# A decoder layer on eight cores: fewer table columns loaded, one table written by memsets, and GpSimd's loads issued behind the sixth weight chunk

## The chip, the cores and the metric

The kernel runs on the 8 cores of one Trainium2 chip, as one program per core with no exchange between the cores. Each core has a matrix engine (PE), a vector engine (DVE), a scalar engine (ACT), a general engine (GpSimd, POOL in the profile) and a queue engine (SyncE, SP) that mostly issues transfers; 16 DMA engines per core carry the transfers of all of them. The metric is the device time in microseconds (us) of the slowest core; lower is better.

## The reference

One inference step of a decoder layer for a prompt of 256 tokens and for eight decoding sequences of 8 new tokens each, in float32. It comes down to this:

```
mod  = silu(c) @ w_ada + b_ada                  # six vectors: shift, scale, gate, twice
u    = x * (1 + scale1) + shift1
q, k, v, f, qr, kr, vr, gr, gA, gB = split(u @ w_in)
oA   = forgetting_attention(q, k, v, log_sigmoid(f + b_f), paged cache_k, cache_v, cache_logf)
S, oR = retention(rope(qr), rope(kr), vr, state)
        # cross part: (q @ S) * g_h ** (t + 1), with g_h = 1 - 2 ** (-5 - h)
oB   = group_norm(oR, eps) * silu(gr)
x    = LN(ALPHA * x + gate1 * ((sigmoid(gA) * (oA @ w_pa) + sigmoid(gB) * (oB @ w_pb)) @ w_o))
a, b = split((x * (1 + scale2) + shift2) @ w_up)
x    = LN(ALPHA * x + gate2 * ((gelu(causal_conv3(a)) * b) @ w_down))
```

The weights are what is large: 696 chunks of 512 KB for each core.

## The kernel before, in words

Every core computes 42 rows: 32 prompt tokens of its own, 2 tokens ahead of them, and the 8 new tokens of its own decoding sequence (`R = 42`). It reads all weights by itself. The host lays them out as one stream of chunks `w[n]`, each 128 partitions by 1024 float32 (4 KB per partition), in the order in which they are used.

SP loads the chunks in that order into 13 slots (`RAW = 13`; 17 behind the attention part). A load is one `sp.dma_start` (line 502); for chunk 13 and later, SP first waits until the chunk that last held the slot has been used (`chunk_used`, semaphore `used`, raised by PE). Beside the stream SP issues: the vector `c` first of all, the identity (128 columns of the table `consts`) behind chunk 0, the activations `x` behind chunk 15, and the rest of `consts` and the table `few` behind chunk 33.

`SCHEDULE` is one list, written by `schedule()`, of everything that happens at and between chunks. Each engine's program walks this list and picks its own jobs: PE the products of a chunk (line 1130) and the small products of the heads, ACT the copies out of PSUM, DVE sums and residuals, POOL the scaling of `x` (`u_f32`), the rotary step (`rope`), copies and the convolution. So the order on each engine is fixed, and only semaphores tie the engines together.

The stream begins with `ada` groups (8 chunks each, weights for `mod`). The small products start at the 41st chunk with the first head's tiles `ka`, `va`, `kr`, `vr`. Those chunks are first split by ACT and DVE into a high and a low part (`w_hi`, `w_lo`), and take three products each. Eight heads of attention and retention are woven between chunks of `ada`, `gr`, `ga`, `gb`; behind them come `pa`, `pb`, `o`, and the 11 rounds of `a`, `b`, `down`.

The names that the change touches:

- `consts` (128 rows, 2341 columns) holds the columns `ident` (128), `eps` (1), `up_to`, `after`, `decay`, `cross` (336), `k_weight`, `state_decay`, `rope`. `cross` is read by DVE once for each half of the heads (`q_cross`), and is 0 for the prompt's columns and a power of the head's decay for the 8 new tokens.
- `few` (84 rows, 1302 columns) holds `sum` (42), `sum_ext` (44), `ident_ada` (4), `mask` (522, read in 42 rows), `new_up_to` (10), `head` (336), `sum_f` (8), `new_decay` (336), the last four read in at most 16 rows. `sum_ext` is loaded a second time, straight from memory into a tile of its own, by POOL.
- POOL begins with nine loads, lines 535 to 543: `b_ada`, `pages`, `row_no`, `ln`, `w_f`, `b_f`, `state`, `w_conv`, `s_conv`, together 794 KB. Then come its memsets, a wait for `page_rows` (DVE makes it from `pages` and `row_no`) and two gathers of `lf_past` (line 556). The gathers of `k_past` and `v_past` stand later, behind the last `u_own`.
- Who waits for these loads: DVE for `b_ada` before the first `mod`; ACT and DVE for all six `late_in` loads where `f_hl` is made (`u_own`, 0); PE for `lf_past` in `key_bias`.

Of the kernel before, what the change touches and what calls it, by code (L numbers as in the profile page):

```python
# [244 lines left out]
def build(nc, a):  # L245
# [137 lines left out]
    with ctx:  # L383
# [35 lines left out]
        sq_made, o_rstd, ob_step, ob_made = (sem(n) for n in ("sq_made", "o_rstd", "ob_step", "ob_made"))  # L419
        m_made, sum_ext_cleared, sum_ext_in = (sem(n) for n in ("m_made", "sum_ext_cleared", "sum_ext_in"))  # L420
        added_free = [sem("added_free0"), sem("added_free1")]
        heads_zero, heads_made, bias_hi_made = sem("heads_zero"), sem("heads_made"), sem("bias_hi_made")
        expand_step, gate1_made, ln_factors, gate2_made = (
            sem(n) for n in ("expand_step", "gate1_made", "ln_factors", "gate2_made"))
# [55 lines left out]
        def chunk_used(eng, n):  # L480
            eng.wait_ge(used, n + 1)
# [12 lines left out]
        @block.sync  # L494
        def _(sp):
            def load(n):

                if GROWN <= n < GROWN + MORE:
                    is_b_taken(sp, "attend", H - 1)
                elif n >= RAW:  # L500
                    chunk_used(sp, LEAVES[n])
                sp.dma_start(raw[SLOT[n]][:], a["w"][n, :, :]).then_inc(landed[SLOT[n]], 16)  # L502

            sp.dma_start(c_raw[:], a["c"]).then_inc(c_in, 16)
            for n in range(RAW):
                load(n)
                if n == 0:
                    sp.dma_start(c_("ident"), a["consts"][:, 0:P]).then_inc(ident_in, 16)
            for n in range(RAW, CHUNKS):
                load(n)  # L510
                if n == RAW + 2:
                    sp.dma_start(x[:], a["x"]).then_inc(x_in, 16)
                if n == RAW + 20:
                    sp.dma_start(consts[:, P:], a["consts"][:, P:]).then_inc(consts_in, 16)
                    sp.dma_start(few[:], a["few"]).then_inc(few_in, 16)

            is_b_taken(sp, "ret_out", H - 1)
            sp.dma_start(a["ret_prompt"].rearrange("h p d -> p h d"), state_p[:]).then_inc(kept_out, 16)
            is_b_taken(sp, "ret_state", H - 1)
            sp.dma_start(a["ret_sample"], state[:]).then_inc(kept_out, 16)  # L520
            sp.wait_ge(own_kept, 2 * H)
            sp.dma_start(a["kv_new"], kv_own[:]).then_inc(kept_out, 16)
            sp.wait_ge(lf_ready, 1)
            sp.dma_start(a["lf"], lf[:]).then_inc(kept_out, 16)
            sp.wait_ge(conv_kept, 2 * NFF)
            sp.dma_start(a["conv"], conv_out[:]).then_inc(out_done, 16)
            for s, made in ((Y_DVE, y_made), (Y_POOL, y_made_2)):
                sp.wait_ge(made, 1)
                sp.dma_start(a["y"][:, s, :], r[:, s, :]).then_inc(out_done, 16)
            sp.wait_ge(kept_out, 4 * 16)  # L530
            sp.wait_ge(out_done, 3 * 16)

        @block.gpsimd
        def _(pool):
            pool.dma_start(b_ada[:], a["b_ada"]).then_inc(small_in, 16)
            pool.dma_start(pages[:], a["pages"].partition_broadcast(P)).then_inc(idx_in, 16)
            pool.dma_start(row_no[:], a["row_no"]).then_inc(idx_in, 16)
            pool.dma_start(ln[:], a["ln"]).then_inc(late_in, 16)
            pool.dma_start(w_f[:], a["w_f"]).then_inc(late_in, 16)
            pool.dma_start(b_f[:], a["b_f"].partition_broadcast(P)).then_inc(late_in, 16)  # L540
            pool.dma_start(state[:], a["state"]).then_inc(late_in, 16)
            pool.dma_start(w_conv[:], a["w_conv"]).then_inc(late_in, 16)
            pool.dma_start(s_conv[:], a["s_conv"]).then_inc(late_in, 16)
            nc.gpsimd.memset(c_silu_of[:, KD * 2:], 0.0).then_inc(cleared, 1)
            for t, used_columns in ((rows, KD * R), (oa, H * R), (ob, H * R)):
                nc.gpsimd.memset(t[:, used_columns:], 0.0).then_inc(cleared, 1)
# [3 lines left out]
                nc.gpsimd.memset(t[:].bitcast(F32), 0.0).then_inc(heads_zero, 1)  # L550
            for t, value in ((ones, 1.0), (mean, 1.0 / P), (ln_mean, 1.0 / D)):
                nc.gpsimd.memset(t[:], value).then_inc(ones_made, 1)
            pool.wait_ge(idx_made, 1)
            settle(pool)
            for g in range(NPG):
                pool.indirect_dma_start(lf_past[:, g, :], None, a["cache_lf"],
                                        bass.IndirectOffsetOnAxis(page_rows[:, g:g + 1], 0)).then_inc(lf_past_in, 16)

            def own_columns(dst, src):
                nc.gpsimd.tensor_copy(dst[:, :, 0:OWN], src[:, :, 0:OWN])  # L560
# [10 lines left out]
            for e in SCHEDULE:  # L571
# [14 lines left out]
                elif what == "u_own":  # L586
# [4 lines left out]
                    if g == 3:  # L591

                        pool.wait_ge(u_own_made, 4)
                        pool.wait_ge(u_lo_made, 4)
                        settle(pool)
                        for t, name in ((k_past, "cache_k"), (v_past, "cache_v")):
                            for n in range(NPG):
                                pool.indirect_dma_start(t[:, n, :], None, a[name],
                                                        bass.IndirectOffsetOnAxis(page_rows[:, n:n + 1], 0)
                                                        ).then_inc(pages_in, 16)  # L600

                        pool.wait_ge(consts_in, 16)
                        pool.wait_ge(ident_in, 16)
                        pool.wait_ge(ones_made, 3)
                        tt(center[:], c_("ident"), mean[:], ALU.subtract).then_inc(center_made, 1)
                        own_columns(rope_own, c_("rope").rearrange("p (n t) -> p n t", n=2)).then_inc(rope_own_made, 1)
# [9 lines left out]
                elif what == "rope":  # L616
                    h = e[2]
                    t = tile["kr"][h % 2]
                    pool.wait_ge(tile_read, TILE_NO["kr", h] + 1)
                    pool.wait_ge(consts_in, 16)  # L620
                    tt(t[:], t[:], c_("rope", n=T), ALU.mult).then_inc(rope_step, 1)
                    tt(k_swap[:], k_swap[:], c_("rope", first=T, n=T), ALU.mult).then_inc(rope_step, 1)
                    pool.wait_ge(rope_step, 2 * h + 2)
# [101 lines left out]
        def _(act):  # L725
# [14 lines left out]
            for e in SCHEDULE:  # L740
# [124 lines left out]
                elif what == "attend":  # L865
                    h = e[1]
                    is_b_written(act, "attend", h)
                    copy(oa[:, h * R:h * R + R], WORK_B[:, 0:R]).then_inc(b_taken, 1)
                elif what == "center":
                    is_a_written(act, "center", 0)  # L870
                    nc.scalar.activation(o_sq[:], WORK_A[:, 0:H * R].rearrange("p (h t) -> p h t", h=H),
                                         ACT.Square).then_inc(sq_made, 1)
                elif what == "variance":
                    is_b_written(act, "variance", 0)
                    nc.scalar.activation(o_sq[:], WORK_B[:, 0:H * R].rearrange("p (h t) -> p h t", h=H), ACT.Sqrt,
                                         bias=c_("eps")).then_inc(b_taken, 1)
                elif what == "norm_part":
                    norm, g = e[1:]
                    s = slice(GB * g, GB * g + GB)
                    act.wait_ge(shifted, 4 * norm + g + 1)  # L880
                    nc.scalar.activation(sq[:, s, :], r[:, s, :], ACT.Square).then_inc(squared, 1)
                elif what == "norm_std":
                    act.wait_ge(var_made, e[1] + 1)
                    nc.scalar.activation(rstd[:], rstd[:], ACT.Sqrt, bias=c_("eps")).then_inc(deviation, 1)

        @block.vector
        def _(dve):
# [23 lines left out]
            dve.wait_ge(small_in, 16)  # L911
            for m in (KD, 4 * KD):
                nc.vector.tensor_scalar(b_ada[:, m:m + KD], b_ada[:, m:m + KD], 1.0, None, ALU.add).then_inc(bias_one, 1)
            dve.wait_ge(idx_in, 32)
            nc.vector.scalar_tensor_tensor(out=page_rows[:], in0=pages[:], scalar=float(PAGE), in1=row_no[:],
                                           op0=ALU.mult, op1=ALU.add).then_inc(idx_made, 1)
            nc.vector.memset(f_z[:], 0.0).then_inc(f_zero, 1)

            for e in SCHEDULE:
# [59 lines left out]
                elif what == "u_parts":  # L979
                    g = e[1]  # L980
                    s = slice(4 * g, 4 * g + 4)
                    dve.wait_ge(u_hi_made, g + 1)
                    tt(u_lo[:, s, :], x[:, s, :], u_hi[:, s, :].bitcast(F32), ALU.subtract).then_inc(u_lo_made, 1)
                elif what == "use3" and e[1] == "qr":
                    g = e[2]
                    s = slice(4 * g, 4 * g + 4)
                    dve.wait_ge(q_roped, g + 1)
                    tt(q_cross[:, s, :], q_ret[:, s, :], c_("cross", first=4 * g * R, n=4 * R).rearrange(
                        "p (h t) -> p h t", h=4), ALU.mult).then_inc(q_cross_made, 1)
                elif what == "use2" and e[1] == "gr":  # L990
# [16 lines left out]
                    tt(f_parts[:, :, H:2 * H], w_f[:], f_parts[:, :, 0:H].bitcast(F32), ALU.subtract  # L1007
                       ).then_inc(f_lo_made, 1)
                elif what == "key_bias":
                    dve.wait_ge(few_in, 16)  # L1010
                    dve.wait_ge(heads_zero, 2)
                    for first in (0, 32):
                        nc.vector.tensor_copy(heads[first:first + H, 0:H * R], c_("head", H)).then_inc(heads_made, 1)
# [114 lines left out]
        def _(pe):  # L1128
# [113 lines left out]
            for e in SCHEDULE:  # L1242
# [23 lines left out]
                    ins.then_inc(a_written, 1)  # L1266
                elif what == "logits_turned":
                    is_a_taken(pe, "logits", 0)
                    pe.wait_ge(consts_in, 16)
                    pe.wait_ge(few_in, 16)  # L1270
                    for c in range(3):
                        n = P if c < 2 else NEW
                        ins = mm(WORK_B[0:n, c * H:(c + 1) * H], f_rows[:, c * P:c * P + n], c_("sum_f", 2 * H),
# [268 lines left out]
```

## Time and profile before

| | |
|---|---|
| median of 3 runs | 1163.61 us (1162.56 to 1164.56) |
| profiled execution, device time | 1161.43 us |
| span of its slowest core (core 7) | 1159.6 us |
| PE, DVE, ACT, POOL busy on core 7 | 81%, 16%, 16%, 12% of the span |
| moved on core 7 | 374.32 MB, mean 323 GB/s |

The span runs from a core's first instruction to its last; the profiled execution's device time is 1.83 us longer. The device time is that of the slowest core. A core's DMA share is the mean busy share of its 16 DMA engines; it can come out a little above 1 in a short stretch, since a packet is counted from its start to its end and packets of two queues overlap.

### The profile page before, as it was taken

What the parts mean: (1) busy time and instruction counts of PE and PEld (TensorE: products, weight loads), DVE (VectorE), ACT (ScalarE), POOL (GpSimd) and SP (SyncE); (2) the same over time, 40 slices, a digit from 0 to 9 for tenths busy, and PEclk for the clock granted to TensorE, in tenths of its full rate; (3) what the DMA queues carried; (4) which work ended last, traced back from release to release, by engine and by line L of the source; (5) the groups of instructions that cost most, each with busy time, mean ns of one, the idle gap of its engine ahead of it and who ended that gap; (6) DMA issues with size and microseconds to landing.
All of it is one profiled execution on the core that took longest, in us unless ns stands there. A gap on an engine that the chain in (4) does not pass through costs nothing.

```text
span 1159.6 us, 12208 instructions; the slowest of 8 cores (1152.3 to 1159.6 us)
## 1 busy us (share of the span) xinstructions
PE 939.1 (81%) x4926; PEld 414.3 (36%) x4926; DVE 184.6 (16%) x370; ACT 180.4 (16%) x357; POOL 139.2 (12%) x275
## 2 busy tenths in 40 slices
PE   5557769999999999999998778777677767777775
PEld 0116136665566566767652112121111111111112
DVE  0001112222223232333221103000000000000003
ACT  0001122332223222323221001100000000000001
POOL 3110221010101010101112000211011001110111
PEclk9888999999999999999999999999999999999999
DMA  8999999999999999999999999999999999999995
GB/s 256 334 323 334 331 328 313 331 325 327 341 323 328 336 310 321 318 320 296 329 328 329 334 328 339 322 337 330 330 333 332 328 335 331 326 338 328 329 337 194
DMA packets 103976, 374.32 MB, mean 323 GB/s; under 512 B 11938, under 2 KB 13518, under 8 KB 103666
## 3 DMA queue, kind: packets, MB, share of 16 engines
q1 hardware_dynamic: 102802, 370.62, 97.1%
q0 software_dynamic: 1120, 2.93, 0.9%
q8 instruction: 39, 0.64, 0.2%
q14 instruction: 15, 0.12, 0.0%
HBM read 371.67 MB, written 1.84 MB: 322 GB/s over the span
## 4 chain that ended last, share of the span: by engine, by line
DMA 57%; PE 40%; DVE 1%; ACT 1%; SPq 0%; issue 0%; POOL 0%; POOLq 0%; DVEq 0%; ACTq 0%
DMA raw<-in_w 57%; PE bank L1130 37%; PE bank L1239 1%; PE bank L1136 1%; DVE w_lo L889 0%; SPq L502 0%; ACT w_hi L727 0%; PE bank L1331 0%; DVE r L889 0%; DVE added L942 0%; ACT k_swap L727 0%; POOL r L569 0%; POOLq L383 0%; ACT q_swap L727 0%; DVE r L973 0%
## 5 line engine op out<-in xcount | busy, mean ns | idle before, releaser
L1130 PE MATMUL bank<-raw,rows 128*64 128x512 f32 x1152 | 299.0, 615 | 80.6 <-DMA raw<-in_w 78.6
L1130 PE MATMUL bank<-raw,c_silu_of 128*32 128x512 f32 x768 | 158.0, 626 | 49.3 <-DMA raw<-in_w 47.8
L1130 PE MATMUL bank<-u_lo,w_hi 128*128 128x266 f32 x512 | 155.1, 303 | 15.5 <-DVE w_lo L889 15.5
L1130 PEld LDWEIGHTS bank<-raw,rows 128*64 128x64 f32 x1152 | 63.1, 136 | 264.6 <-DMA raw<-in_w 194.0
L1130 PE MATMUL bank<-u_hi,w_lo 128*128 128x266 f32 x512 | 149.6, 292 | 0.0
L1130 PE MATMUL bank<-u_hi,w_hi 128*128 128x266 f32 x512 | 149.4, 292 | 0.0
L1130 PE MATMUL bank<-raw,hidden 128*64 128x512 f32 x352 | 96.1, 626 | 38.6 <-DMA raw<-in_w 37.6
L727 ACT ACTIVATE row_buf<-bank 128x512 f32<-128x512 f32 x76 | 45.3, 595 | 511.0 <-PE bank L1130 510.9
L1130 PEld LDWEIGHTS bank<-u_lo,w_hi 128*128 128x128 f32 x512 | 100.0, 195 | 57.9 <-issue 50.9
L889 DVE TENSOR_TENSOR w_lo<-raw,w_hi 128x1024 fp32r<-128x1024 f32 x64 | 82.1, 1294 | 219.5 <-ACT w_hi L727 219.5
L942 DVE TENSOR_REDUCE added<-bank 128x168 f32<-128x336 f32 x41 | 20.8, 507 | 520.2 <-PE bank L1239 520.2
L1130 PEld LDWEIGHTS bank<-u_hi,w_hi 128*128 128x128 f32 x512 | 100.1, 195 | 0.0
L1130 PEld LDWEIGHTS bank<-u_hi,w_lo 128*128 128x128 f32 x512 | 99.8, 195 | 0.0
L727 ACT ACTIVATE w_hi<-raw 128x1024 fp32r<-128x1024 f32 x64 | 66.8, 1051 | 43.6 <-DMA raw<-in_w 43.5
L1130 PEld LDWEIGHTS bank<-raw,c_silu_of 128*32 128x32 f32 x768 | 25.4, 110 | 127.8 <-DMA raw<-in_w 81.8
L1130 PEld LDWEIGHTS bank<-raw,hidden 128*64 128x64 f32 x352 | 18.2, 136 | 107.7 <-DMA raw<-in_w 89.2
L1130 PE MATMUL bank<-raw,merged 128*64 128x512 f32 x128 | 34.5, 617 | 14.0 <-DMA raw<-in_w 13.6
L707 POOL COPY a_ext<-s_conv 128x8 f32<-128x8 f32 x11 | 2.1, 191 | 351.7 <-ACTq L820 351.7
L1239 PE MATMUL bank<-consts,row_buf 128*128 128x128 f32 x260 | 42.6, 287 | 1.6 <-ACT row_buf L727 1.4
L1239 PEld LDWEIGHTS bank<-consts,row_buf 128*128 128x128 f32 x260 | 28.2, 142 | 39.6 <-issue 33.6
L641 POOL TENSOR_SCALAR probs<-probs,smx 42x522 f32<-42x522 f32 x8 | 12.7, 1592 | 196.3 <-DVE smx L1069 196.3
L584 POOL TENSOR_SCALAR x<-x,mod 128x258 f32<-128x258 f32 (+1 forms) x32 | 14.0, 456 | 82.0 <-DVE mod L889 82.0
(225 smaller groups left out, 506.1 us busy)
## 6 DMA issues: line engine op xcount, KB each, us to landing
raw<-in_w SPq DMA_DIRECT2D x696, 512.0 KB, 18.3
x<-in_x SPq DMA_DIRECT2D x1, 2128.0 KB, 24.7
consts<-in_consts SPq DMA_DIRECT2D x1, 1106.5 KB, 23.1
state<-in_state POOLq DMA_DIRECT2D x1, 512.0 KB, 11.0
out_ret_prompt<-state_p SPq DMA_DIRECT2D x1, 512.0 KB, 14.7
out_ret_sample<-state SPq DMA_DIRECT2D x1, 512.0 KB, 14.3
few<-in_few SPq DMA_DIRECT2D x1, 427.2 KB
out_kv_new<-kv_own SPq DMA_DIRECT2D x1, 336.0 KB, 3.6
```

Of the source, the lines that this page charges most:

```text
L584: nc.gpsimd.tensor_scalar(x[:, k, s:t], x[:, k, s:t], mod[:, KD + k, col:col + 1], mod[:, k, col:col + 1], ALU.mult, ALU.add).then_inc(u_f ...
L641: nc.gpsimd.tensor_scalar(probs[:], probs[:], smx[:, 5:6], None, ALU.mult).then_inc(probs_made, 1)
L707: nc.gpsimd.tensor_copy(a_ext[q][:, :, QP:QP + 2], s_conv[:, k, :]).then_inc(hist, 1)
L727: return nc.scalar.activation(out, in_, ACT.Copy, scale=scale)
L889: return nc.vector.tensor_tensor(out, in0, in1, op)
L942: nc.vector.tensor_reduce(both[:], halves, AX.X, ALU.add).then_inc(turn_is_read(unit), 1)
L1130: return nc.tensor.matmul(out, lhsT, rhs, start=start, stop=stop, skip_group_check=True)
L1136: ins = nc.tensor.transpose(out[0:m, c * P:(c + 1) * P], src[:, c * P:c * P + m], c_("ident"))
L1239: ins = nc.tensor.transpose(TURN[n % 2][:, b * P:(b + 1) * P], block, c_("ident"))
```

## The change

Five edits.

1. SP loads `ident` behind chunk 2 in place of chunk 0, and loads `b_ada`, which POOL loaded first of all, right behind it.
2. The rest of `consts` comes in two pieces, 1312 and 564 columns wide, which leave out `eps` and `cross`. POOL writes `eps` with one memset, and `cross` with one for the zeros and 64 of a single column each.
3. `few` comes in two pieces: 42 rows of `mask`, and 16 rows of what follows it. The first 90 columns are no longer loaded.
4. POOL's memsets come first. Its eight other loads stand behind a wait for six used chunks (`chunk_used(pool, 5)`).
5. The gathers of `lf_past` stand ahead of those of `k_past`, behind the last `u_own`. DVE makes `page_rows` at the first `u_parts`.

Waits that are new: POOL for six used chunks, ACT for `eps_made`, DVE for `cross_made` before `q_cross`.

```diff
             for n in range(RAW):
                 load(n)
-                if n == 0:
+                if n == 2:
                     sp.dma_start(c_("ident"), a["consts"][:, 0:P]).then_inc(ident_in, 16)
+                    sp.dma_start(b_ada[:], a["b_ada"]).then_inc(small_in, 16)
...
                 if n == RAW + 20:
-                    sp.dma_start(consts[:, P:], a["consts"][:, P:]).then_inc(consts_in, 16)
-                    sp.dma_start(few[:], a["few"]).then_inc(few_in, 16)
+                    cross_at, eps_end = CONST["cross"][0], CONST["eps"][0] + 1
+                    for first, end in ((eps_end, cross_at), (cross_at + H * R, N_CONST)):
+                        sp.dma_start(consts[:, first:end], a["consts"][:, first:end]).then_inc(consts_in, 16)
+                    mask_at, rest_at = FEW["mask"][0], FEW["new_up_to"][0]
+                    for rows_of_few, first, end in ((R, mask_at, rest_at), (2 * H, rest_at, N_FEW)):
+                        sp.dma_start(few[0:rows_of_few, first:end], a["few"][0:rows_of_few, first:end]
+                                     ).then_inc(few_in, 16)
...
-            pool.dma_start(b_ada[:], a["b_ada"]).then_inc(small_in, 16)
-            pool.dma_start(pages[:], a["pages"].partition_broadcast(P)).then_inc(idx_in, 16)
...
-            pool.dma_start(s_conv[:], a["s_conv"]).then_inc(late_in, 16)
             nc.gpsimd.memset(c_silu_of[:, KD * 2:], 0.0).then_inc(cleared, 1)
...
-            pool.wait_ge(idx_made, 1)
-            settle(pool)
-            for g in range(NPG):
-                pool.indirect_dma_start(lf_past[:, g, :], None, a["cache_lf"],
-                                        bass.IndirectOffsetOnAxis(page_rows[:, g:g + 1], 0)).then_inc(lf_past_in, 16)
+            nc.gpsimd.memset(c_("eps"), EPS).then_inc(eps_made, 1)
+            cross = c_("cross").rearrange("p (h t) -> p h t", h=H)
+            nc.gpsimd.memset(cross[:, :, 0:QP], 0.0).then_inc(cross_made, 1)
+            for h in range(H):
+                for t in range(TS):
+                    power = (1.0 - 2.0 ** (-5.0 - h)) ** (t + 1.0)
+                    nc.gpsimd.memset(cross[:, h, QP + t:QP + t + 1], power).then_inc(cross_made, 1)
+            chunk_used(pool, 5)
+            pool.dma_start(pages[:], a["pages"].partition_broadcast(P)).then_inc(idx_in, 16)
...
+            pool.dma_start(s_conv[:], a["s_conv"]).then_inc(late_in, 16)
...
                         pool.wait_ge(u_own_made, 4)
                         pool.wait_ge(u_lo_made, 4)
+                        pool.wait_ge(idx_made, 1)
                         settle(pool)
+                        for n in range(NPG):
+                            pool.indirect_dma_start(lf_past[:, n, :], None, a["cache_lf"],
+                                                    bass.IndirectOffsetOnAxis(page_rows[:, n:n + 1], 0)
+                                                    ).then_inc(lf_past_in, 16)
...
-                        pool.wait_ge(consts_in, 16)
+                        pool.wait_ge(consts_in, 32)
```

POOL's instructions at the start of its program, before: the nine loads, then the first memsets.

```order
L535 DMA b_ada<-in_b_ada 128x96
L536 DMA pages<-in_pages 128x2
L537 DMA row_no<-in_row_no 128x2
L538 DMA ln<-in_ln 128x64
L539 DMA w_f<-in_w_f 128x128
L540 DMA b_f<-in_b_f 128x8
L541 DMA state<-in_state 128x1024
L542 DMA w_conv<-in_w_conv 128x176
L543 DMA s_conv<-in_s_conv 128x88
L544 MEMSET c_silu_of 128x32
```

The same engine in the changed program, from the last of the memsets that it had before. The three rows of `consts` are `eps`, the zeros of `cross` and its 64 columns; the wait for six used chunks stands between them and the loads.

```order
L550 MEMSET ln_mean 128x128
L551 MEMSET consts 128x1
L553 MEMSET consts 128x8x34
L557 MEMSET consts 128x1 x64
L559 DMA pages<-in_pages 128x2
L560 DMA row_no<-in_row_no 128x2
L561 DMA ln<-in_ln 128x64
L562 DMA w_f<-in_w_f 128x128
L563 DMA b_f<-in_b_f 128x8
L564 DMA state<-in_state 128x1024
L565 DMA w_conv<-in_w_conv 128x176
L566 DMA s_conv<-in_s_conv 128x88
```

So what POOL issued first it now issues behind 66 small memsets and a wait on PE; `b_ada` has left its queue.

SP's queue from its first transfer, before (`raw` with a number is a slot of the weight chunks):

```order
L504 DMA c_raw<-in_c 128x32
L502 DMA raw_49<-in_w 128x1024
L508 DMA consts<-in_consts 128x128
L502 DMA raw_50<-in_w 128x1024
L502 DMA raw_51<-in_w 128x1024
L502 DMA raw_52<-in_w 128x1024
```

And in the changed program:

```order
L505 DMA c_raw<-in_c 128x32
L503 DMA raw_49<-in_w 128x1024
L503 DMA raw_50<-in_w 128x1024
L503 DMA raw_51<-in_w 128x1024
L509 DMA consts<-in_consts 128x128
L510 DMA b_ada<-in_b_ada 128x96
L503 DMA raw_52<-in_w 128x1024
```

Two chunks have moved ahead of the identity, and `b_ada` stands ahead of the fourth chunk.

POOL at the end of the last `u_own`, in the changed program; before, the row of `lf_past` is not there, and the others stand in the same order.

```order
L569 COPY rows<-x 128x4x32
L570 COPY rows<-x 128x4x10
L607 DMA lf_past<-in_cache_lf,page_rows 128x8 x2
L612 DMA k_past<-in_cache_k,page_rows 128x1024 x2
L612 DMA v_past<-in_cache_v,page_rows 128x1024 x2
L578 TENSOR_TENSOR center<-consts,mean 128x128
```

Two gathers have been put ahead of the four that were there.

## Rows read from the trace of the kernel before

**Rows 1.** The page's DMA queues: packets, MB, share of 16 engines' span.
```profile
q1 hardware_dynamic: 102802, 370.62, 97.1%
q0 software_dynamic: 1120, 2.93, 0.9%
```

**Rows 2.** SP's waits over the span: us in total, times, longest us.
```profile
SPq L502 <- PE bank L1130: 711.7, 541, 6.9
```

**Rows 3.** The chain that ended last, core 7: start us, us, what.
```profile
126.00 44.22 DMA raw<-in_w x2
...
215.37 17.32 PE bank L1130 x101
...
616.39 17.61 DMA raw<-in_w
```

**Rows 4.** Windows of core 7: busy us of each engine (instructions), PEclk, DMA share, GB/s.
```profile
2.00:4.00 2.00, 0.00 (x0) 0.00 (x0) 0.84 (x3) 0.26 (x2) 2.00 (x5) 1.00 0.54 50
...
10.00:12.00 2.00, 1.92 (x4) 0.18 (x4) 0.19 (x2) 0.00 (x0) 0.72 (x1) 1.00 0.76 106
...
300.00:500.00 200.00, 195.91 (x1298) 128.47 (x1296) 59.60 (x101) 56.35 (x108) 26.54 (x32) 1.00 0.99 324
...
800.00:1000.00 200.00, 143.32 (x567) 33.50 (x567) 4.20 (x10) 10.14 (x26) 16.17 (x45) 0.99 1.00 333
```

**Rows 5.** Spans of three of the eight cores.
```profile
core 2: 1152.3 us, clock 0.972
...
core 6: 1155.7 us, clock 0.978
core 7: 1159.6 us, clock 0.980
```

**Rows 6.** DMA from 0 to 20 us, of cores 2, 6 and 7 in turn.
```profile
DMA packets 2013, 5.47 MB, mean 273 GB/s; under 512 B 547, under 2 KB 691, under 8 KB 2013
...
DMA packets 1891, 5.03 MB, mean 251 GB/s; under 512 B 533, under 2 KB 677, under 8 KB 1891
...
DMA packets 1736, 4.47 MB, mean 223 GB/s; under 512 B 514, under 2 KB 658, under 8 KB 1736
```

**Rows 7.** POOL's queue: 0 to 20 us (cores 7, 2), then core 7 150 to 160, 615 to 635.
```profile
q0 software_dynamic: 480, 0.82, 25.4%
...
q0 software_dynamic: 480, 0.82, 17.4%
...
q0 software_dynamic: 402, 1.50, 39.9%
...
q0 software_dynamic: 64, 0.01, 0.5%
```

**Rows 8.** DMA issues of core 7: KB each, median us to landing.
```profile
consts<-in_consts SPq DMA_DIRECT2D x1, 1106.5 KB, 23.1
...
s_conv<-in_s_conv POOLq DMA_DIRECT2D x1, 44.0 KB, 13.2
```

**Rows 9.** Timeline of core 7: start us, us, instruction, idle before and releaser.
```profile
0.33 0.10 POOL L1517 MEMSET const-bfloat16-1.0<- 128x1 bf16 x1
...
5.75 0.53 POOL L543 DMA_DIRECT2D s_conv<-in_s_conv  x1
...
21.24 1.05 PE L1130 MATMUL bank<-raw,c_silu_of 128*32 128x512 f32 x4 [0.17 <-DMA raw<-in_w]
...
55.69 0.29 ACT L727 ACTIVATE f_hl<-w_f 128x128 fp32r<-128x128 f32 x1
```

**Rows 10.** Tiles `lf_past` and `k_past`, core 7: ns min/median/max, first and last start us.
```profile
L1130 PE MATMUL bank<-consts,lf_past x4: 270/272/273, 193.4 to 193.8; 128*8 128x128 f32 x4
L556 POOL DMA_INDIRECT lf_past<-in_cache_lf,page_rows x2: 981/1018/1056, 11.3 to 12.6; - x2
...
L1130 PE MATMUL bank<-k_past,q_fox x16: 379/379/379, 218.1 to 595.9; 128*42 128x256 f32 x16
L598 POOL DMA_INDIRECT k_past<-in_cache_k,page_rows x2: 966/980/995, 146.2 to 147.5; - x2
```

More of the change, by code:

```diff
@@ L421, in build @@
         added_free = [sem("added_free0"), sem("added_free1")]
+        eps_made, cross_made = sem("eps_made"), sem("cross_made")
         heads_zero, heads_made, bias_hi_made = sem("heads_zero"), sem("heads_made"), sem("bias_hi_made")
@@ L534, in _ @@
         def _(pool):
-            pool.dma_start(b_ada[:], a["b_ada"]).then_inc(small_in, 16)
-            pool.dma_start(pages[:], a["pages"].partition_broadcast(P)).then_inc(idx_in, 16)
[L537 to L542, printed above, removed]
-            pool.dma_start(s_conv[:], a["s_conv"]).then_inc(late_in, 16)
             nc.gpsimd.memset(c_silu_of[:, KD * 2:], 0.0).then_inc(cleared, 1)
@@ L552, in _ @@
                 nc.gpsimd.memset(t[:], value).then_inc(ones_made, 1)
-            pool.wait_ge(idx_made, 1)
-            settle(pool)
-            for g in range(NPG):
-                pool.indirect_dma_start(lf_past[:, g, :], None, a["cache_lf"],
-                                        bass.IndirectOffsetOnAxis(page_rows[:, g:g + 1], 0)).then_inc(lf_past_in, 16)
+            nc.gpsimd.memset(c_("eps"), EPS).then_inc(eps_made, 1)
[7 more added lines that the diff above has]
+            pool.dma_start(pages[:], a["pages"].partition_broadcast(P)).then_inc(idx_in, 16)
+            pool.dma_start(row_no[:], a["row_no"]).then_inc(idx_in, 16)
+            pool.dma_start(ln[:], a["ln"]).then_inc(late_in, 16)
+            pool.dma_start(w_f[:], a["w_f"]).then_inc(late_in, 16)
+            pool.dma_start(b_f[:], a["b_f"].partition_broadcast(P)).then_inc(late_in, 16)
+            pool.dma_start(state[:], a["state"]).then_inc(late_in, 16)
+            pool.dma_start(w_conv[:], a["w_conv"]).then_inc(late_in, 16)
+            pool.dma_start(s_conv[:], a["s_conv"]).then_inc(late_in, 16)
             def own_columns(dst, src):
@@ L619, in _ @@
                     pool.wait_ge(tile_read, TILE_NO["kr", h] + 1)
-                    pool.wait_ge(consts_in, 16)
+                    pool.wait_ge(consts_in, 32)
                     tt(t[:], t[:], c_("rope", n=T), ALU.mult).then_inc(rope_step, 1)
@@ L874, in _ @@
                     is_b_written(act, "variance", 0)
+                    act.wait_ge(eps_made, 1)
                     nc.scalar.activation(o_sq[:], WORK_B[:, 0:H * R].rearrange("p (h t) -> p h t", h=H), ACT.Sqrt,
@@ L913, in _ @@
                 nc.vector.tensor_scalar(b_ada[:, m:m + KD], b_ada[:, m:m + KD], 1.0, None, ALU.add).then_inc(bias_one, 1)
-            dve.wait_ge(idx_in, 32)
-            nc.vector.scalar_tensor_tensor(out=page_rows[:], in0=pages[:], scalar=float(PAGE), in1=row_no[:],
-                                           op0=ALU.mult, op1=ALU.add).then_inc(idx_made, 1)
             nc.vector.memset(f_z[:], 0.0).then_inc(f_zero, 1)
@@ L981, in _ @@
                     s = slice(4 * g, 4 * g + 4)
+                    if g == 0:
+                        dve.wait_ge(idx_in, 32)
+                        nc.vector.scalar_tensor_tensor(out=page_rows[:], in0=pages[:], scalar=float(PAGE),
+                                                       in1=row_no[:], op0=ALU.mult, op1=ALU.add
+                                                       ).then_inc(idx_made, 1)
                     dve.wait_ge(u_hi_made, g + 1)
@@ L987, in _ @@
                     dve.wait_ge(q_roped, g + 1)
+                    dve.wait_ge(cross_made, 1 + H * TS)
                     tt(q_cross[:, s, :], q_ret[:, s, :], c_("cross", first=4 * g * R, n=4 * R).rearrange(
@@ L1009, in _ @@
                 elif what == "key_bias":
-                    dve.wait_ge(few_in, 16)
+                    dve.wait_ge(few_in, 32)
                     dve.wait_ge(heads_zero, 2)
@@ L1268, in _ @@
                     is_a_taken(pe, "logits", 0)
-                    pe.wait_ge(consts_in, 16)
-                    pe.wait_ge(few_in, 16)
+                    pe.wait_ge(consts_in, 32)
+                    pe.wait_ge(few_in, 32)
                     for c in range(3):
```

## The prediction

> **What bounds the kernel now.** I read the DMA queues first. SP's queue holds the 16 DMA engines for 97.1% of the span and POOL's for 0.9% [rows 1]: there is hardly a stretch without transfers. The waits of SP say the same from the other side: it waits 711.7 us in 541 pieces for PE to use a chunk [rows 2], so it is never late in asking, and a chunk is requested as soon as a slot is free. The chain then shows three parts [rows 3]. Up to about 170 us it runs through the loads of chunks (44.22 us of it at 126.00). From there to 616 us it runs through PE's products (17.32 us at 215.37 is one of some dozens of such pieces). From 616.39 us it runs through loads again, to the tail. The windows give the rates: 333 GB/s where the loads bound (800 to 1000 us), 324 GB/s at a share of 0.99 in the middle, with PE busy 195.91 of 200 us [rows 4].
>
> For this change it matters that all of its edits but one lie before 170 us. There, transfers bound. What they gain shifts the start of PE's long stretch, that one shifts the last stretch, and nothing between has room to take it back. The one edit that lies later, the gathers at 146 us, moves bytes by position and not in number.
>
> The front is the part that runs badly. In its first 20 us core 7 moves 4.47 MB [rows 6]; at 333 GB/s it would be 6.7 MB, so 6.6 us are lost there. About 3 us are the ramp: from 2 to 4 us it moves 50 GB/s at a share of 0.54. But from 10 to 12 us, long past the ramp, it moves 106 GB/s at a share of 0.76 [rows 4]. The cores differ in just this: core 2 moves 5.47 MB in 20 us and core 6 5.03 MB [rows 6], and their spans are 7.3 and 3.9 us shorter than core 7's [rows 5].
>
> **Fewer bytes.** `consts` loses 337 columns over 128 partitions, 337 x 128 x 4 = 172.5 KB (thousands of bytes) of a transfer of 1106.5 KB [rows 8]. `few` was 84 x 1302 x 4 = 437.5 KB and becomes 42 x 522 x 4 + 16 x 690 x 4 = 131.9 KB, so it loses 305.6 KB. Together 0.478 MB; at 333 GB/s [rows 4] that is **1.44 us**. Two more transfers are issued by SP, but SP has time to spare [rows 2]. From below, the saved rows would be worth nothing if the engines were waiting for slots; they aren't here, before 170 us. The sum by bytes is 1.44 us.
>
> The Trainium skill ("DMA: Bandwidth & Descriptors", why a DMA increments its semaphore by 16) says that SP's transfers run on the largest number of engines up to 16 that divides the slowest dimension. By that rule the 84 rows of `few` sat on 14 engines, 6 rows of 5.2 KB each, against an even share of 27.3 KB per engine. As an estimate from that page and the rate above, the saving would be 1.6 us and not 1.44 us. No row here shows single engines.
>
> **The front without POOL's loads.** POOL's queue takes 25.4% of the first 20 us on core 7, which is 5.1 us of all 16 engines, and 17.4% or 3.5 us on core 2, for 0.82 MB [rows 7]. What should they cost? Between 150 and 160 us that queue carries 4 KB rows: 1.50 MB for 39.9% of 10 us, 2.66 us per MB [rows 7]. At that price `state` (0.52 MB, also 4 KB rows) costs 1.4 us. The rest, 0.30 MB in rows of 8 to 704 bytes, then costs 5.1 - 1.4 = 3.7 us on core 7 and 2.1 us on core 2. In steady flow small rows were cheaper: the two loads of `sum_ext`, 84 rows of 176 bytes, lie in the stretch from 615 to 635 us and take 0.5% of it, 0.1 us [rows 7]. Scaled to the 1280 small rows (eight loads of 128 and 256 gathered ones) that is 1.5 us.
>
> So moving them out of the front gains between nothing (the price sticks to the rows) and 3.7 - 1.5 = 2.2 us (they cost what `sum_ext` cost). I take the middle, **1.1 us**, since 176-byte rows are fewer per packet than those here and core 2 stands between the two. The idle share that comes with them, 0.24 of the 2 us from 10 to 12 [rows 4], is 0.5 us; I take 0.3 us of it. The ramp stays: chunk 0 has the same place, and the 64 KB of the identity give way to another chunk.
>
> **What is hidden.** The 66 memsets are single columns, like the 0.10 us ones at the start [rows 9]: at most 6.6 us, while POOL would wait anyway. Its wait ends when the sixth chunk is used, before at 21.24 + 1.05 = 22.3 us [rows 9]; six chunks are 3.1 MB, so it can't be before about 13 us. Behind the wait stand all of POOL's later jobs; the first is the copy of `x`. The eight loads take 8 x 0.53 = 4.2 us to issue [rows 9] and the last landed 13.2 us after its issue [rows 8]: 22.3 + 4.2 + 13.2 = 39.7 us, against 55.69 us, where ACT first needs them [rows 9]. That is 16 us of cover; without it ACT would stand, and behind it the copies of PE's rows.
>
> The two gathers cost POOL 1.0 us each at 146 us. The first read of `k_past` is at 218.1 us, 70 us behind its issue, and `lf_past` is read at 193.4 us, 47 us after the new place [rows 10]. Both are free; so are the new waits for `eps` and `cross`: both are made by memsets ahead of the wait, and read only behind the first tiles.
>
> **Sum.** 1.44 + 1.1 + 0.3 = 2.8 us. The profiled execution took 1161.43 us (a span of 1159.6 us and 1.83 us around it), and would take 1158.6 us. It lies 2.2 us below the median of 1163.61 us; from the median the same step gives **1160.8 us**, 0.24% less.
>
> **Rivals.**
>
> *Only the bytes count.* What POOL no longer moves at 5 us it moves at 22 us on the same engines, and the price of a small row is its own. For it: shares add up to the full engines in both places. Against it: the cores differ by up to 1.6 us in what the same packets took [rows 7]. It gives 1163.61 - 1.44 = 1162.2 us. The Trainium skill has this as a rule ("DMA: Bandwidth & Descriptors", issuing engines are not separate DMA queues): transfers of all issuers share the same 16 engines, so spreading or moving them saves only issue time. That the two queues' shares at 150 to 160 us come with an undiminished stream is in line with it. Chance 0.25.
>
> *The whole front comes back.* If core 7 moved 333 GB/s from 4 us on, it would have 5.3 MB by 20 us, 0.86 MB more than now, 2.6 us. Spans fall faster than that with the bytes of the front: 7.3 us for 1.00 MB on core 2, 3.9 us for 0.56 MB on core 6 [rows 5, 6], about 7 us per MB, which would be 6.0 us. With the bytes saved this is 4.0 to 7.4 us less: 1159.6 to 1156.2 us. Chance 0.20.
>
> *Nothing arrives.* PE's long middle stretch, 195.91 of 200 us busy [rows 4], sets its own pace, and its start is tied to something that does not move (the activations, the scaling of `x`). Then the time stays at 1163.6 us. Against it: the chain enters that stretch from a load [rows 3]. Chance 0.10.
>
> *Slower: the small rows are dearer in full flow.* At the front they use engines that are partly idle (shares 0.54 and 0.76 [rows 4]). At 22 us the stream is complete, and each engine must alternate between 4 KB packets and packets of small rows, right where `x` is on its way. If they cost twice the 3.7 us, the time is 1163.61 - 1.44 + 3.7 = 1165.9 us. It turns slower than before once their price exceeds 3.7 + 1.44 = 5.1 us, and would be told from no change above 7.5 us. Chance 0.10.
>
> **How the numbers follow.** My forecast has 0.35, with a range of its own from 1159.8 to 1162.1 us (the small rows' price at either bound). About 0.2%, or 2.3 us, is what can be told from no change here. The forecast lies just beyond it, with some three quarters of its chance (0.26), the whole front adds 0.20 and the bytes alone 0.05: faster 0.51. Slower is most of the last rival, 0.08. The rest, 0.41, is the same. The range reaches into both outer cases: 1157.3 to 1164.8 us.
>
> **What would show it.** DMA from 0 to 20 us above 5.0 MB on the slowest core, with POOL's queue near nothing before 14 us, and the hole at 10 to 12 us gone. POOL's queue behind about 15 us with less than 3.7 us for its small loads. 373.84 MB moved in all. No wait of ACT for the late loads, none of PE for `lf_past`. I am wrong if POOL's queue takes as much engine time in its new place as before, or if the front is as slow with the chunks alone.

## The result, and the profile after

The changed kernel takes 1161.34 us (median of 38 runs, 1159.16 us at the lowest) against 1163.31 us for the kernel before in as many runs beside it. The ratio is 0.9983, with a 95% interval from 0.9978 to 0.9988: 2.0 us less, of 1.4 to 2.6 us. The forecast was 2.8 us less. The gain is there, 0.8 us smaller than forecast, and just inside what I had called no telling difference (0.2%): to that outcome I had given 0.41, to a larger gain 0.51.

Two measures are used below. The ratio compares times, which are those of the slowest of eight cores. Finer is the mean span: the mean over the eight cores of a run, then over the runs, set against the kernel before on the same chip; it is given as a difference in us with its 95% interval. Runs disturbed by a low clock on one die lengthened a few intervals of the ratio; the mean spans leave out every run over 0.5% above the fastest of its kernel.

The page after, DMA queues, columns as in [rows 1]:

```profile
q1 hardware_dynamic: 103080, 370.19, 96.5%
q0 software_dynamic: 1088, 2.89, 1.0%
...
DMA packets 104223, 373.85 MB, mean 322 GB/s; under 512 B 12098, under 2 KB 13678, under 8 KB 104040
```

The page before had 374.32 MB, so the 0.478 MB are gone. SP's queue fell by 0.6% of the span, but POOL's did not fall: 1.0% for 2.89 MB on core 6 against 0.9% for 2.93 MB on core 7 in [rows 1], though it no longer carries `b_ada`.

The front did change as described. These are cores 6 (the slowest), 1 and 0 of the profiled execution, from 0 to 20 us, columns as in [rows 6]:

```profile
DMA packets 1767, 5.03 MB, mean 252 GB/s; under 512 B 443, under 2 KB 571, under 8 KB 1766
DMA packets 1842, 5.30 MB, mean 265 GB/s; under 512 B 453, under 2 KB 581, under 8 KB 1841
DMA packets 1791, 5.12 MB, mean 256 GB/s; under 512 B 446, under 2 KB 574, under 8 KB 1790
```

Every core moves 5.03 MB or more, where before it was 4.36 to 5.47 MB, 4.47 MB on the slowest [rows 6]; the mean of the eight rose from 4.79 to 5.15 MB. The hole at 10 to 12 us is gone. But look at core 6 a little later, in the windows (columns as in [rows 4]), and at what POOL's queue does there:

```profile
10.00:12.00 2.00, 2.00 (x8) 0.36 (x8) 0.00 (x0) 0.00 (x0) 0.00 (x0) 1.00 1.05 365
...
24.00:26.00 2.00, 2.00 (x12) 0.56 (x8) 0.36 (x2) 0.00 (x0) 0.00 (x0) 1.00 1.35 262
26.00:28.00 2.00, 0.15 (x2) 0.00 (x0) 0.00 (x0) 0.00 (x0) 0.00 (x0) 1.00 0.59 111
```

```profile
q0 software_dynamic: 78, 0.09, 79.5%
q1 hardware_dynamic: 119, 0.43, 55.2%
...
q0 software_dynamic: 37, 0.09, 35.7%
q1 hardware_dynamic: 37, 0.13, 23.1%
```

The first pair of the second fence is 24 to 26 us, the second 26 to 28 us. This is the hole of 10 to 12 us of the kernel before (106 GB/s at a share of 0.76, [rows 4]), moved with the loads: 78 packets of POOL's queue carry 0.09 MB and take 79.5% of 2 us of 16 engines, 326 ns each. Packets of the two queues overlap there (the shares sum to 1.35), so this is how long the packets lasted and not what the stream lost; it still moved 262 GB/s, and the loss shows in the next window, with 111 GB/s. On seven of the eight cores the lowest window of 2 us between 20 and 30 us moves 106 to 243 GB/s; core 0 has no such hole.

By 60 us the two kernels stand level. POOL's queue from 0 to 60 us on cores 6, 1 and 0, first before, then after:

```profile
q0 software_dynamic: 480, 0.82, 7.5%
...
q0 software_dynamic: 480, 0.82, 7.5%
...
q0 software_dynamic: 480, 0.82, 8.3%
```

```profile
q0 software_dynamic: 384, 0.76, 7.3%
...
q0 software_dynamic: 384, 0.76, 9.4%
...
q0 software_dynamic: 384, 0.76, 3.5%
```

Over the eight cores it is 6.2% on average (3.7 us of all engines), before 7.7% (4.6 us) with `b_ada` and the gathers of `lf_past` in it. For each packet that is the same: 3.7 us for 384 packets is 154 ns of one engine, 4.6 us for 480 packets is 155 ns. All queues together moved 18.27 MB by 60 us, before 18.31 MB.

The covers held. These rows are core 6: POOL's first late load, its last, and ACT's use of them; then the gathers and their reads.

```profile
17.92 0.75 POOL L559 DMA_DIRECT2D pages<-in_pages  x1 [13.02 <-PE bank L1148]
...
21.85 0.54 POOL L566 DMA_DIRECT2D s_conv<-in_s_conv  x1
```

```profile
L741 ACT ACTIVATE f_hl<-w_f x1: 293/293/293, 55.8 to 55.8; 128x128 fp32r<-128x128 f32 x1
...
L1148 PE MATMUL bank<-consts,lf_past x4: 270/272/273, 193.0 to 193.3; 128*8 128x128 f32 x4
L607 POOL DMA_INDIRECT lf_past<-in_cache_lf,page_rows x2: 990/1032/1074, 143.2 to 144.6; - x2
```

POOL waited 13 us for the sixth chunk, used 4 us sooner than on core 7 before, and issued the last load at 21.85 us; it landed 12.8 us later, 21 us ahead of ACT, which took `w_f` at 55.8 us, as before [rows 9]. `lf_past` was asked for at 143.2 us and read at 193.0 us [rows 10 have 193.4].

### The profile page after: what moved, and what is told of

It is laid out like the page before. It is cut to its first block, busy times and chain, and to the rows that moved or that the text cites. A ratio compares the mean times of both kernels' runs of the same rounds, so it can differ in the third digit from the quotient of the medians.

```text
span 1160.9 us, 12279 instructions; the slowest of 8 cores (1152.6 to 1160.9 us)
## 1 busy us (share of the span) xinstructions
PE 939.0 (81%) x4926; PEld 411.8 (35%) x4926; DVE 185.1 (16%) x370; ACT 180.3 (16%) x357; POOL 140.0 (12%) x340
## 3 DMA queue, kind: packets, MB, share of 16 engines
q0 software_dynamic: 1088, 2.89, 1.0%
## 4 chain that ended last, share of the span: by engine, by line
DMA 57%; PE 40%; DVE 1%; SPq 1%; ACT 1%; issue 0%; POOL 0%; POOLq 0%; ACTq 0%; DVEq 0%
DMA raw<-in_w 57%; PE bank L1148 37%; PE bank L1257 2%; PE bank L1154 1%; SPq L503 1%; DVE w_lo L904 0%; PE bank L1349 0%; ACT w_hi L741 0%; DVE r L904 0%; DVE added L954 0%; ACT k_swap L741 0%; POOL r L578 0%; POOLq L383 0%; ACT q_swap L741 0%; DVE r L985 0%
## 5 line engine op out<-in xcount | busy, mean ns | idle before, releaser
L1148 PE MATMUL bank<-raw,rows 128*64 128x512 f32 x1152 | 302.1, 620 | 81.5 <-DMA raw<-in_w 79.8
L945 DVE TENSOR_REDUCE mod<-bank 128x8 f32<-128x32 f32 x24 | 4.5, 187 | 120.6 <-PE bank L1257 120.6
```

Source lines behind the costliest of these rows:

```text
L945: nc.vector.tensor_reduce(mod[:, s, :], strips, AX.X, ALU.add).then_inc(turn_is_read(unit), 1)
L1148: return nc.tensor.matmul(out, lhsT, rhs, start=start, stop=stop, skip_group_check=True)
```

## The experiments

Each table row sets a kernel against the kernel before on the same chip.

| kernel | ratio, 95% interval | mean span, us |
|---|---|---|
| e1_bytes | 0.9966 (0.9954 to 0.9978) | -2.8 ± 0.7 |
| e2_order | 0.9995 (0.9985 to 1.0004) | -0.6 ± 0.5 |
| e3_rows | 0.9972 (0.9959 to 0.9985) | -2.8 ± 0.5 |
| e4_packed | 0.9969 (0.9958 to 0.9981) | -2.8 ± 0.5 |
| e0_change (the change itself) | 0.9983 (0.9959 to 1.0007) | -2.1 ± 0.8 |
| e5_few | 1.0009 (0.9976 to 1.0042) | -1.2 ± 0.7 |
| e6_consts | 0.9988 (0.9979 to 0.9997) | -0.9 ± 0.5 |
| e7_front_packed | 0.9989 (0.9957 to 1.0021) | -3.2 ± 0.7 |
| e8_few84 | 1.0251 (1.0235 to 1.0267) | +26.9 ± 1.9 |
| e9_few80 | 1.0297 (1.0257 to 1.0337) | +25.1 ± 2.5 |
| e10_sp_packed | 0.9973 (0.9962 to 0.9984) | -2.5 ± 0.6 |
| e11_front_packed (e7 again) | 0.9988 (0.9964 to 1.0011) | -2.9 ± 0.5 |

The first four ran on one chip, the next four on a second, the last four on a third. The kernel before took 1164.13, 1160.06 and 1159.08 us there, so times are compared within a chip only. The mean span of e9_few80 rests on two runs, that of e8_few84 on four.

**The change split in two: e1_bytes and e2_order.**

```diff
 # e1_bytes, against the kernel before
-  sp.dma_start(consts[:, P:], ...); sp.dma_start(few[:], ...)
+  consts in two pieces without eps and cross, few in two pieces, as in the change
+  POOL, behind its other memsets: eps, cross (66 memsets)
 # e2_order, against the changed kernel
-  consts in two pieces, few in two pieces, eps and cross by memsets
+  sp.dma_start(consts[:, P:], ...); sp.dma_start(few[:], ...)
```

> The kernel before with the saved bytes alone (edits 2 and 3): consts and few in trimmed pieces, eps and cross by memsets, POOL's nine loads and the identity where they were. Theory A (the whole gain is the bytes): 1.4 to 1.6 us less than before, ratio 0.9987. Theory B (the bytes and the front each gave a part): the same 1.44 us here. Theory C (the front gave it all, the bytes nothing): ratio 1.000.

> The changed kernel with consts and few loaded whole again, so that only the order is changed (edits 1, 4 and 5). Theory A (what POOL's small rows cost goes with them): ratio 1.000, and over the eight cores POOL's queue takes about as much engine time in the first 60 us as before (7.7% there). Theory B (my forecast): 1.4 us less, ratio 0.9988, and POOL's queue at some 5%. Theory C: 2 us less.

The bytes alone gave all of it and more: 0.9966, a mean span 2.8 us shorter, where each theory had them at 1.6 us or less. The order alone gave 0.9995, an interval that holds no change at all; 0.6 us by the mean span, against the 1.4 us of my forecast. POOL's queue took 6.0% of the first 60 us in e2_order and 8.1% in e1_bytes. That lies between the 7.7% of theory A and the 5% of theory B, but `b_ada` and the gathers are carried elsewhere in e2_order; for each packet left in the queue (384 against 480) it is 150 ns, against 155 ns before. The price of a packet stayed, as theory A has it.

That e1_bytes has a lower ratio than the change itself (0.9983, on another chip) raised the question whether the order costs something. So the change was run beside the next three.

**The two tables apart: e0_change, e5_few, e6_consts.**

```diff
 # e5_few, against the kernel before
-  sp.dma_start(few[:], a["few"])
+  few in two pieces (42 rows of mask, 16 rows of the rest)
 # e6_consts, against the kernel before
-  sp.dma_start(consts[:, P:], a["consts"][:, P:])
+  consts in two pieces, eps and cross by memsets
```

> The changed kernel itself, on the same chip as the next three, so that it can be set beside them. It is known at ratio 0.9983. If the order really costs something beside the saved bytes (e1_bytes came out at 0.9966 on another chip), it stays near 0.998; if the two agree, it comes out at 0.9966 to 0.9975 here too. Read by the mean span of the eight cores: the saved bytes alone gave 2.8 us there.

> The kernel before with only few trimmed (42 rows of mask, 16 rows of the rest). By bytes 305.6 KB at 333 GB/s: 0.92 us. If its 84 rows sat on 14 engines only, six rows each: 1.08 us. If few is what is dear beyond its bytes (e1_bytes gained 2.8 us of mean span where the bytes make 1.44 us): 1.8 to 2.3 us.

> The kernel before with only consts trimmed (two pieces without eps and cross, which POOL writes by memsets). By bytes 172.5 KB: 0.52 us. If the rows of 8.8 KB are what is dear: 1.3 to 1.9 us of mean span.

By the mean span `few` gives 1.2 us, `consts` 0.9 us, together 2.0 ± 1.0 us; the whole change gives 2.1 us on the same chip. What is left for the order is 0.0 ± 1.0 us. For `few` this rests on the mean span alone: its ratio, 1.0009, shows no gain, within a wide interval. The 2.8 us of e1_bytes and these 2.0 us lie within each other's intervals. Both single gains are above their bytes (0.92 and 0.52 us), by less than their intervals; it is e1_bytes, at 2.8 ± 0.7 us against 1.44, that stands clear of the bytes.

**What makes POOL's loads dear: e3_rows and e4_packed.**

```diff
 # e3_rows, against the changed kernel
-  pool.dma_start(pages[:], a["pages"].partition_broadcast(P))   # and b_f alike
+  pool.dma_start(pages[:], a["pages"])                           # 128 rows laid out by the host
 # e4_packed, against the changed kernel
-  eight loads: pages, row_no, ln, w_f, b_f, state, w_conv, s_conv
+  pool.dma_start(packed[:], a["packed"])                         # one table, 128 rows of 1504 columns
```

> The changed kernel with pages and b_f laid out by the host as 128 rows, so that no load reads one address 128 times. If those repeated reads make the hole behind 22 us (POOL packets of 0.4 us and more each), the hole is gone, POOL's queue falls from 6.2% of the first 60 us to under 4.5%, and the time is up to 1.5 us below the changed kernel: ratio to before 0.997. If small rows as such cost it, nothing moves: 0.998.

> The changed kernel with POOL's eight late loads packed by the host into one table and loaded by one POOL transfer of 128 rows of about 6 KB, issued at the same place. If small rows or many small transfers make the hole, POOL's queue takes about 2.1 us of engine time for 0.77 MB (2.66 us per MB), 3.5% of the first 60 us, the hole is gone and the ratio to before is 0.9965 to 0.997. If the hole comes from anything else at that moment (the cores of a pair getting in each other's way), it stays and the ratio is 0.998.

POOL's queue from 0 to 60 us, core 0 of e3_rows and of e4_packed:

```profile
q0 software_dynamic: 384, 0.76, 4.3%
...
q0 software_dynamic: 144, 0.77, 4.0%
```

Over the eight cores it is 4.6% in e3_rows and 4.0% in e4_packed, against 5.9 to 6.2% in the three profiles that have the same loads at the same place. In e3_rows nothing is different but that `pages` and `b_f` no longer read one address 128 times; that is worth about 0.9 us of all engines. The hole became shallower but did not go, though the expectation had it gone: the lowest window of 2 us between 20 and 30 us moves 214 to 291 GB/s on the eight cores, against 106 to 243 GB/s on seven cores of the changed kernel. The packed load costs 2.4 us for 0.77 MB, 3.1 us per MB, not far above the 2.66 us per MB of the gathers [rows 7] and the 2.1 us expected. With it the hole is gone (268 GB/s or more on every core), here on core 1 of e4_packed:

```profile
24.00:26.00 2.00, 0.10 (x1) 0.00 (x0) 0.36 (x2) 0.00 (x0) 0.00 (x0) 1.00 1.00 302
26.00:28.00 2.00, 1.05 (x4) 0.14 (x4) 0.00 (x0) 0.00 (x0) 0.00 (x0) 1.00 0.94 327
```

So the small rows made it, the repeated reads a good part of them. The time is another matter. Both kernels stand at 0.997, but so does e1_bytes on the same chip, whose small rows are neither moved nor packed: the mean spans of e1_bytes, e3_rows and e4_packed agree within 0.7 us. That e3_rows and e4_packed beat the changed kernel (0.9983) is not shown by these runs either, as that one ran on another chip.

**The packed load at the front, and on SP: e7_front_packed, e10_sp_packed, e11_front_packed.**

```diff
 # e7_front_packed and e11_front_packed, against e1_bytes
   pool.dma_start(b_ada[:], a["b_ada"])
-  eight loads
+  pool.dma_start(packed[:], a["packed"])
 # e10_sp_packed, against e4_packed
-  chunk_used(pool, 5); pool.dma_start(packed[:], a["packed"])
+  sp.dma_start(packed[:], a["packed"])        # b_ada in it, behind chunk 2
```

> The saved bytes, POOL's loads at the front as before, but the eight behind b_ada packed into one transfer of 128 rows of 6 KB. If small rows are dear wherever they stand, POOL's queue falls from 7.7% of the first 60 us to about 5% and the mean span is 1.5 us below that of e1_bytes, 4 us below before. If the first microseconds are slow whatever is loaded: as e1_bytes, 2.8 us below before.

> The changed kernel with all nine small loads, b_ada too, packed into one table of 128 rows of 6.3 KB and loaded by SP behind chunk 2, so that POOL loads nothing before the gathers. If small rows are the cost, the mean span is as e11_front_packed or up to 0.5 us less, 3.2 to 3.7 us below before. If POOL's queue itself slows the stream (two queues on the same engines), it is 1 us below e11_front_packed.

> e7_front_packed once more, on the same chip as e10_sp_packed: 3.2 us of mean span below before, as there.

Packed at the front, POOL's queue takes 5.2% of the first 60 us in both runs of this kernel (7.7% before, 8.1% in e1_bytes), and by 60 us the cores have moved 18.6 MB, 0.3 MB more than before. The mean span is 3.2 and 2.9 us below before, not the 4 us expected, and so 0.1 to 0.4 us beyond the 2.8 us of e1_bytes, where 1.5 us was expected. Beside the changed kernel on the same chip, e7_front_packed is 1.1 us shorter (± 0.9 us), by its median 1156.78 against 1157.84 us, an interval that only just excludes zero. The traces lean the same way: by 170 us the eight cores of e7_front_packed have moved 0.36 MB more than those of e0_change, 1.1 us at 333 GB/s. But e4_packed is 0.37 MB ahead of e1_bytes at that mark, on one chip too, and its span is no shorter (0.0 ± 0.7 us). So that packing frees the engines is shown; that it shortens the kernel is not settled. On SP's queue the same load brings no more: e10_sp_packed, 2.5 us below before, differs from e11_front_packed by 0.4 ± 0.6 us. With long rows, no effect of the place or the queue can be told.

**What a load of `few` costs: e8_few84, e9_few80.**

```diff
 # SP, at every 12th chunk of the stretch of a, b and down, 16 times
+  sp.wait_ge(few_in, 16 * (again // 12 + 1))
+  sp.dma_start(few[0:84, :], a["few"][0:84, :]).then_inc(few_in, 16)      # e9_few80: 0:80
```

> The kernel before, with few loaded 16 more times (all 84 rows, the same values), one at every 12th chunk of the stretch of a, b and down, where loads bound and few is read no more. 7.00 MB more. If the rows spread evenly over 16 engines: 21.0 us more at 333 GB/s. If 84 rows sit on 14 engines with six rows of 5.2 KB each: 500 KB more on the fullest engine, 24.0 us at a sixteenth of that rate. If such a transfer is dear beyond that: more.

> The same with 80 of the 84 rows, which divide by 16: 6.67 MB more. Both theories give 20.0 us here (five rows on each of 16 engines). The difference to e8_few84 tells them apart: 1.0 us if rows are spread evenly, 4.0 us if 84 rows sit on 14 engines.

The packet counts of the pages of e8_few84 and e9_few80:

```profile
DMA packets 105545, 381.33 MB, mean 321 GB/s; under 512 B 12162, under 2 KB 13742, under 8 KB 105234
```

```profile
DMA packets 105513, 380.99 MB, mean 322 GB/s; under 512 B 12194, under 2 KB 13774, under 8 KB 105202
```

The kernel before had 103976 packets, 11938 of them under 512 B. Sixteen loads of 84 rows added 1569, 98 each: 84 rows and 14 more, and those 14 are the small ones (224 under 512 B in all). Those of 80 rows added 1537, 96 each: 80 rows and 16 small ones (256 in all). That fits a load of 84 rows on 14 engines and one of 80 rows on 16, with one small packet from each engine. It is the rule of the Trainium skill that the prediction weighed ("DMA: Bandwidth & Descriptors", why a DMA increments its semaphore by 16): the trace agrees in the count.

The time does not separate them. A load of 84 rows cost 26.9 / 16 = 1.7 us and one of 80 rows 1.6 us, both dearer than their bytes (1.3 us) and, for 80 rows, than the rule (1.25 us). The difference of 1.8 ± 3.1 us holds both 1.0 and 4.0 us, and the ratios even stand the other way round (1.0251 and 1.0297). The granted clock was lower in these two kernels, 0.95 against 0.98 in the records of the cores, so part of the cost may be PE's and not the transfer's. This stays open. That such a load costs more than its bytes fits the 1.2 us of e5_few, and the cause of the excess is not shown.

## Why the prediction was right in sign, and where it missed

The total came near for the wrong reason. The term for the bytes was too small by 0.6 to 1.4 us, the two terms for the front were too large by about as much, and the errors largely cancelled. That the forecast missed by only 0.8 us is luck.

**Bytes, 1.44 us.** The direction held, the term was too small. The two tables gave 2.0 us (0.9 and 1.2) on one chip and 2.8 us on another. The repeated loads of `few` cost 1.6 to 1.7 us each where the bytes make 1.3 us, at a lower clock. I had the warning that it might be dearer, and left it out of the sum since no row showed single engines; but that estimate, 1.6 us for both tables, falls short of 2.8 ± 0.7 us too. What makes the bytes dearer than their rate is open.

**The front, 1.1 + 0.3 us: the step that failed.** I priced the small rows in flow by the two loads of `sum_ext`, 0.1 us for 84 rows. The order alone brought 0.6 ± 0.5 us and a ratio of 0.9995, and between e0_change and the two tables 0.0 ± 1.0 us is left over. The price went with the rows: about 155 ns for a packet of POOL's queue in either place, and a hole of 111 GB/s at 26 us in place of 106 GB/s at 10 us. `sum_ext` was the wrong yardstick. Its 64 packets took 0.1 us [rows 7], 25 ns each, and it reads no address twice; e3_rows shows that the repeated reads are one large part of the price, 0.9 us of the 2.3 us that the small rows take (3.7 less 1.4 for `state`). The rest of the gap to 25 ns is not explained. "The idle share that comes with them" moved with them too.

**The front's bytes were no measure of gain.** The prediction took the 20 us mark as the sign of success, and it came out as foretold: above 5.0 MB on every core. But loads that are only postponed leave the 20 us mark and are paid for by 60 us: the cores were 0.36 MB ahead at 20 us and level at 60 us (18.27 MB against 18.31 MB). The 7 us per MB across cores, used in a rival, was a correlation that the change did not follow.

**The rivals.** "Only the bytes count" (1162.2 us, 0.25) is what happened in mechanism; its time, 1.4 us below before, falls short of the 2.0 us that came, since it shared the undersized term. The Trainium skill's rule beside it ("DMA: Bandwidth & Descriptors", issuing engines are not separate DMA queues) is about who issues a load, not when: e10_sp_packed and e11_front_packed agree with it (0.4 ± 0.6 us apart). "The whole front comes back" would be 4.0 us or more, and "nothing arrives" no gain: both lie outside 1.4 to 2.6 us. "The small rows are dearer in full flow" did not happen either: POOL's queue took 3.7 us with `state` in it, where that rival has 7.4 us for the small rows alone.

**What was hidden stayed hidden.** The late loads, the gathers and the waits for `eps` and `cross` cost nothing that the traces show: 21 us of slack for the late loads, 50 us for the gathers. The memsets were costed at 6.6 us at most and took 2.5 us; but they were not without effect (below).

## What to carry to other kernels

Where transfers bound, as here, moving loads in time gained little or nothing (0.6 ± 0.5 us and 0.0 ± 1.0 us); count what has moved at a mark behind both the old and the new place, not at the front. The engine time of a queue divided by its packets finds the dear ones: here rows of 8 to 704 bytes, above all those that read one address for every partition. Packing them into one table with 6 KB rows closed the hole and brought POOL's queue from 3.7 to 2.4 us of the engines, but of the time it brought 1.1 ± 0.9 us in one comparison and nothing in the other. The bytes that nobody reads, or that a memset can write, were the safe gain, 2.0 to 2.8 us: take them first, and measure them alone.

## What the runs showed of the hardware

**POOL's memsets hold up DVE.** In the changed kernel POOL runs its memsets while DVE makes `silu(c)`. Core 6, POOL and DVE from the timeline:

```profile
2.73 2.17 POOL L557 MEMSET consts<- 128x1 f32 x64
...
3.20 1.64 DVE L920 TENSOR_SCALAR c_exp<-c_exp 128x32 f32<-128x32 f32 x1 [3.20 <-ACT c_exp L752]
```

DVE's operation ends as the last memset does, 1.64 us where it took 0.18 to 0.30 us before. Here chunk 0 lands later still, so nothing waits. In e7_front_packed, where the 64 memsets start at 4.6 us, it took 3.4 us on core 0, and PE started on it instead of on the chunk:

```profile
7.42 1.92 PE L1145 MATMUL bank<-raw,c_silu_of 128*32 128x512 f32 x4 [7.42 <-DVE c_silu_of L903]
```

The Trainium skill ("SBUF — State Buffer", SBUF: two separate sides) tells of a port pair that a DVE instruction in a 2-port mode and a GpSimd instruction exclude each other from, each for a whole instruction. These rows agree that DVE's `tensor_scalar` is held up beside memsets, but here it was held for the whole train of them and not for one. What it costs in time was not measured by itself.

**Cores differ in the price of the same packets.** The same 384 packets held the engines for 3.5% of 60 us on core 0 and 9.4% on core 1. In e2_order, with the same loads, it was 5.1 to 7.0%; with the repeated reads gone it is 4.1 to 5.1% (e3_rows), with long rows 3.7 to 4.2% (e4_packed), one profiled execution each. The spread is smallest where no address is read twice; why the same packets fare so differently from core to core was not tried.
